# The last norm of an expert layer: all rows normed without the last expert, its 64 rows normed alone and stored by an indirect DMA

**Profile.** How to read it: one execution, slowest core, us unless ns; L and a number is a source line. 1 busy time by engine, 2 the same in 40 slices (tenths; PEclk the granted TensorE clock), 3 DMA queues, 4 the chain that set the end, 5 groups by cost and what they waited for, 6 DMA issues and landing times.

```text
span 1250.1 us, 13617 instructions
## 1 busy us (share of the span) xinstructions
PE 1167.7 (93%) x5780; PEld 588.4 (47%) x5780; DVE 258.4 (21%) x485; ACT 194.3 (16%) x355; POOL 137.9 (11%) x69
## 2 busy tenths in 40 slices
PE   8999999999999999998899889988997998899996
PEld 6887778888733433432243324323432432243332
DVE  3032557627600010010001000200110020002013
ACT  4244444142000000010000001000000000000021
POOL 4454334331002000000000000000000000000001
PEclk9999999999999999999999999999999999999999
DMA  9432222247799999999999999999999999999996
GB/s 374 177 135 80 92 96 105 115 186 329 299 380 428 431 412 430 426 435 434 431 427 434 433 431 430 434 432 428 434 431 432 429 434 432 430 427 428 427 428 254
DMA packets 28068, 444.65 MB, mean 356 GB/s; under 512 B 4480, under 2 KB 4864, under 8 KB 9728
## 3 DMA queue, kind: packets, MB, share of 16 engines
q1 hardware_dynamic: 25728, 441.89, 83.9%
q10 hardware_dynamic: 2304, 2.24, 0.5%
HBM read 442.02 MB, written 2.10 MB: 355 GB/s over the span
## 4 chain that ended last, share of the span: by engine, by line
PE 65%; DMA 30%; DVE 2%; ACT 1%; issue 1%; POOL 0%; SPq 0%; DVEq 0%; POOLq 0%; ACTq 0%
DMA ring<-in_w_exp 30%; PE bank L1317 17%; PE bank L1365 14%; PE bank L1188 5%; PE bank L1279 4%; PE bank L829 3%; PE bank L831 3%; PE bank L834 3%; PE bank L1013 1%; PE bank L1015 1%; PE bank L1014 1%; PE bank L1247 1%; PE bank L818 1%; PE bank L1349 1%; PE bank L969 1%
## 5 line engine op out<-in xcount | busy, mean ns | idle before, releaser
L1317 PE MATMUL bank<-ring,yt 128*64 128x512 f32 x2000 | 450.3, 604 | 43.5 <-DMA ring<-in_w_exp 43.4
L1317 PEld LDWEIGHTS bank<-ring,yt 128*64 128x64 f32 x2000 | 145.4, 139 | 337.1 <-issue 287.7
L1365 PE MATMUL bank<-ring,yt 128*64 128x512 f32 x944 | 214.2, 607 | 21.5 <-DMA ring<-in_w_exp 16.6
L1365 PEld LDWEIGHTS bank<-ring,yt 128*64 128x64 f32 x944 | 68.0, 139 | 146.8 <-issue 130.3
L1717 DVE TENSOR_TENSOR work<-bank,work 128x512 f32<-128x512 f32 x32 | 22.1, 692 | 378.0 <-PE bank L1317 378.0
L767 ACT ACTIVATE work<-bank 128x512 f32<-128x512 f32 x32 | 19.1, 597 | 484.5 <-PE bank L1317 484.5
L552 POOL TENSOR_SCALAR stat<-stat 128x1 f32<-128x1 f32 x4 | 2.5, 618 | 832.5 <-ACT work L808 832.4
L541 POOL TENSOR_TENSOR piece<-ring,piece 128x1024 fp32r<-128x1024 f32 x31 | 74.3, 2397 | 91.2 <-ACT piece L597 91.2
L1728 DVE TENSOR_TENSOR xT<-bank,xT 128x512 f32<-128x512 f32 x56 | 38.7, 692 | 137.1 <-PE bank L1279 137.1
L1188 PE MATMUL bank<-yt,res 128*128 128x128 f32 x512 | 60.0, 276 | 0.0
L1188 PEld LDWEIGHTS bank<-yt,res 128*128 128x128 f32 x512 | 58.4, 192 | 0.8 <-issue 0.8
(11 more groups left out here) (246 smaller groups left out, 1072.7 us busy)
## 6 DMA issues: line engine op xcount, KB each, us to landing
ring<-in_w_exp SPq DMA_DIRECT2D x66, 4096.0 KB, 29.9
ring<-in_w_exp SPq DMA_DIRECT2D x39, 2048.0 KB, 29.1
ring<-in_dense SPq DMA_DIRECT2D x12, 2048.0 KB, 7.8
ring<-in_w_exp SPq DMA_DIRECT2D x6, 3072.0 KB, 28.3
ring<-in_w_exp SPq DMA_DIRECT2D x14, 1024.0 KB, 28.0
ring<-in_x_turned SPq DMA_DIRECT2D x4, 512.0 KB, 6.6
ring<-in_dense SPq DMA_DIRECT2D x4, 512.0 KB, 9.2
res<-in_na_bias SPq DMA_DIRECT2D x1, 2048.0 KB, 27.1
```

The lines of the kernel that those rows point to most:

```text
L1317: mm = nc.tensor.matmul(bank[2 * g + n % 2][64 * c:64 * c + 64, :], xeT[:, kk, 64 * e:64 * e + 64], exp_rhs(j, first, k, c), start=kk == 0 ...
L1365: mm = nc.tensor.matmul(bank[5][64 * n:64 * n + 64, :], hidT[:, s, 64 * c:64 * c + 64], exp_rhs(j, first, s, n), start=(g, c, s) == (0, 0, ...
```

**Starting point.**

| what | value |
| --- | --- |
| median of 3 runs | 1252.83 us (1252.2 to 1253.14) |
| profiled execution, span | 1250.1 us |
| TensorE busy | 1167.7 us (93%) |
| VectorE, ScalarE, GpSimd busy | 258.4, 194.3, 137.9 us |
| DMA over the span | 444.65 MB, 356 GB/s |
| chain that ended last | TensorE 65%, DMA 30%, VectorE 2%, ScalarE 1%, issue 1% |

**Reference program.**

```python
def expert_choice_moe(x, w_router, w_gate, w_up, w_down):
    cap = EC_CAPACITY_FACTOR * S // N_EXPERTS          # 64 rows for each of 16 experts
    affinity = softmax(einsum('bsd,de->bse', x, w_router), axis=-1)
    gates, idx = lax.top_k(jnp.swapaxes(affinity, 1, 2), cap)
    xe = gather rows idx of x
    hid = silu(einsum('becd,edf->becf', xe, w_gate)) * einsum('becd,edf->becf', xe, w_up)
    ye = einsum('becf,efd->becd', hid, w_down) * gates[..., None]
    return zeros((S, D)).at[idx].add(ye)               # a row can be chosen by several experts

def reference(x, mem, ...):
    x = layer_norm(DN_ALPHA * x + hybrid_mixer(x, ...), ln1_g, ln1_b)
    x = layer_norm(DN_ALPHA * x + memory_cross_attention(x, mem, ...), ln2_g, ln2_b)
    x = layer_norm(DN_ALPHA * x + expert_choice_moe(x, ...), ln3_g, ln3_b)
    return x
```

**Patch.** Every row's base (residual, all experts but the last) is normed and stored while the last expert still runs. The 64 rows of the last expert are laid out from `y_acc` into the PSUM bank of its down projection by one-hot matmuls, 64 rows in two halves of 512 columns on 128 partitions; the down projection adds to them there, with the gate already in the hidden values. Their statistics are joined over the two halves by a small matmul, they are normed alone, and GpSimd stores them by an indirect DMA over the rows stored before, after those stores have landed. The norm's gain and bias come in as single rows ahead of the experts' loop and are spread over the partitions by GpSimd. The row numbers and gates of the 64 rows come from small matmuls with the one-hot matrix. The core of the diff:

```diff
+    c[:, C_HALF_ROW:C_HALF_ROW + 2 * TT:2] = 2 * (P * np.arange(TT)[None, :] + i[:, None])
+    c[:, C_HALF] = i // 64
...
-        last_y = [ye[:, 512 * e:512 * e + 512] for e in range(2)]
+        last_y = ye[:, 0:512]
+        last_rows, last_g, last_b = work[:, 2048:2560], work[:, 2560:3072], kv[:, 512:1024]
+        half_sum = kv[:, 1024:1152]
+        of_token = cst[:, C_HALF_ROW:C_HALF_ROW + 2 * TT].rearrange("p (t n) -> p t n", t=TT)
+        ln3_rows = [work[0:1, 2048:3072], kv[0:1, 1024:2048]]
...
+            for row, to in zip((ln3_g, ln3_b), ln3_rows):
+                sp.dma_start(to, row).then_inc(ln_in, 16)
...
-            for a, row in enumerate((ln3_g, ln3_b)):
-                sp.dma_start(ln[:, a, :], row.to_broadcast([P, D])).then_inc(ln_in, 16)
-            for t in range(TT - 1):
+            for t in range(TT):
                 sp.wait_ge(normed, 2 * TT + t + 1)
                 sp.dma_start(out[0, P * t:P * t + P, :], y_acc[:, t, :]).then_inc(stored, 16)
-            for a in range(2):
-                sp.wait_ge(normed, 3 * TT + a)
-                cols = slice(512 * a, 512 * a + 512)
-                sp.dma_start(out[0, S - P:S, cols], y_acc[:, TT - 1, cols]).then_inc(stored, 16)
-            sp.wait_ge(stored, 16 * (TT + 1))
+            sp.wait_ge(stored, 16 * TT)
+            sp.wait_ge(rows_stored, 16)
...
-            for t in range(TT):
-                last_inverse_std(t)
+            pool.wait_ge(ln_in, 32 * 3)
+            for a in range(2):
+                nc.gpsimd.partition_broadcast(ln[:, a, :], ln3_rows[a]).then_inc(ln_spread, 1)
+            for n in range(2 * TT, 3 * TT):
+                inverse_std(n)
+            pool.wait_ge(half_stats, 1)
+            nc.gpsimd.memset(row_rstd, 0.0).then_inc(half_set, 1)
+            pool.wait_ge(half_set, 2)
+            pool.wait_ge(row_var_ready, 1)
+            nc.gpsimd.tensor_tensor(row_rstd, row_var, neg_half, ALU.pow).then_inc(row_rstd_ready, 1)
+            pool.wait_ge(slots_kept, 1)
+            pool.wait_ge(row_gained, 1)
+            nc.gpsimd.memset(var_eps, 0.0).then_inc(half_set, 1)
+            pool.wait_ge(half_set, 3)
+            pool.wait_ge(stored, 16 * TT)
+            pool.wait_ge(rows_normed, 1)
+            nc.gpsimd.indirect_dma_start(out.rearrange("o s (n c) -> (o s n) c", n=2),
+                                         bass.IndirectOffsetOnAxis(ap=half_row[:, 0:1], axis=0), last_rows, None)\
+                .then_inc(rows_stored, 16)
...
-                        nc.scalar.activation(last_y[e], bank[5][:, :], ACT.Copy).then_inc(last_ye, 1)
+                        nc.scalar.activation(last_y, bank[5][:, :], ACT.Copy).then_inc(last_ye, 1)
+                        act.wait_ge(ln_spread, 2)
+                        for a, to in enumerate((last_g, last_b)):
+                            for n in range(2):
+                                h = slice(64 * n, 64 * n + 64)
+                                nc.scalar.activation(to[h, :], ln[h, a, 512 * n:512 * n + 512], ACT.Copy).then_inc(ln_halved, 1)
...
-            keep_silu(LAST, 1, 0)
-            act.wait_ge(last_kept, 2 * TT)
-            for t in range(TT):
-                if t:
-                    act.wait_ge(parts_summed, t)
-                nc.scalar.activation(junk, y_acc[:, t, :], ACT.Copy, scale=-1.0 / D, accum_out=minus_parts[:, t:t + 1])\
-                    .then_inc(parts_summed, 1)
-            keep_hidden(LAST, 1, 0, last_hidT[0])
-            keep_silu(LAST, 1, 1)
-            keep_hidden(LAST, 1, 1, last_hidT[1])
-            act.wait_ge(exp_used, LAST * CPP + CPP)
-            nc.scalar.activation(last_y[1], bank[5][:, :], ACT.Copy, accum_out=last_y_sum).then_inc(last_ye, 1)
-            act.wait_ge(parts_summed, TT)
-            for t in range(TT):
-                act.wait_ge(last_gained, t + 1)
-                if t:
-                    act.wait_ge(squared, t)
-                nc.scalar.activation(junk, tile_psum(t), ACT.Square, bias=minus_mean(t), accum_out=row_sq(t)).then_inc(squared, 1)
+            for g in range(2):
+                keep_silu(LAST, 1, g)
+                keep_hidden(LAST, 1, g, last_hidT[g])
...
+            def find_slots():
+                pe.wait_ge(gates_set, 1)
+                for n in range(2):
+                    for t in range(TT):
+                        mm = nc.tensor.matmul(pv[1][64 * n:64 * n + 64, 0:2], pick[:, t, 1, :], of_token[:, t, :],
+                                              start=t == 0, stop=t == TT - 1)
+                mm.then_inc(slots_found, 1)
...
-            def start_tile(t, halves=(0, 1)):
-
-                for n in halves:
-                    nc.tensor.matmul(two[TILE_BANKS[t]][:, n, :], ident, y_acc[:, t, 512 * n:512 * n + 512],
-                                     start=True, stop=False)
+                    mm = nc.tensor.matmul(pv[n][:, :], scat[h, t, :], last_y[h, :], start=True, stop=True)
+                mm.then_inc(last_mixed, 1)
+
+            def lay_rows():
+                for n in range(2):
+                    for t in range(TT):
+                        mm = nc.tensor.matmul(bank[5][64 * n:64 * n + 64, :], pick[:, t, 1, :],
+                                              y_acc[:, t, 512 * n:512 * n + 512], start=t == 0, stop=False)
+                mm.then_inc(rows_laid, 1)
...
-                                                  exp_rhs(j, False, s, n), start=(g, c, s) == (0, 0, 0),
+                                                  exp_rhs(j, False, s, n), start=False,
...
-                start_tile(2)
...
-                start_tile(3, (0,))
-                pe.wait_ge(last_ye, 2)
-                for t in range(TT):
-                    mm = nc.tensor.matmul(bank[5][:, t:t + 1], last_scat[1][:, t, :], last_y_sum, start=True, stop=True)
-                mm.then_inc(means_summed, 1)
-                for t in range(TT):
-                    if t == TT - 1:
-                        pe.wait_ge(means_kept, 1)
-                        start_tile(t, (1,))
-                    last_scatter(1, t, [bank[2 * TILE_BANKS[t] + n] for n in range(2)], start=False).then_inc(tile_done, 1)
+                pe.wait_ge(half_sum_set, 1)
+                pe.wait_ge(half_stats, 1)
+                nc.tensor.matmul(bank[4][:, 0:2], half_sum, half_mv, start=True, stop=True).then_inc(halves_joined, 1)
...
-                                start_tile(0)
+                                lay_rows()
                             if last and j == CPE + 5:
                                 turn_hid(0)
-                                start_tile(1)
...
+            def norm_sums(t):
+                for a in range(2):
+                    link(nc.vector.bn_stats(bn[:, a, :], y_acc[:, t, 512 * a:512 * a + 512]))
+                norm(y_acc, t, 2 * TT + t)
...
+                def keep_slots():
+                    dve.wait_ge(slots_found, 1)
+                    nc.vector.tensor_tensor(half_row[:, :], pv[1][:, 0:1], cst[:, C_HALF:C_HALF + 1], ALU.add)
+                    nc.vector.tensor_copy(slot_gate, pv[1][:, 1:2]).then_inc(slots_kept, 1)
+
+                def set_half_sum():
+                    a, b = ident[:, 0:64], ident[:, 64:128]
+                    a, b = (bass.AP(v.tensor, v.offset, [list(v.ap[0]), [0, 2], [1, 64]]) for v in (a, b))
+                    dve.wait_ge(ln_spread, 2)
+                    link(nc.vector.tensor_tensor(half_sum.rearrange("p (a n) -> p a n", a=2), a, b, ALU.add))
+                    nc.vector.tensor_scalar(half_sum, half_sum, 0.5, None, ALU.mult).then_inc(half_sum_set, 1)
...
+                        if e and last:
+                            nc.vector.scalar_tensor_tensor(hid[g], bank[2 * g + 1][:, :], slot_gate, silu[g], ALU.mult, ALU.mult)\
+                                .then_inc(hid_ready, 1)
+                        else:
+                            nc.vector.tensor_tensor(hid[g], bank[2 * g + 1][:, :], silu[g], ALU.mult).then_inc(hid_ready, 1)
                         if e and last and g == 0:
                             add_last(3)
+                            dve.wait_ge(rows_laid, 1)
+                            dve.wait_ge(ln_spread, 2)
+                        if e and last:
+                            for t in range(2 * g, 2 * g + 2):
+                                norm_sums(t)
...
-            def last_gain(t):
-                dve.wait_ge(tile_done, t + 1)
-                nc.vector.scalar_tensor_tensor(y_acc[:, t, :], tile_psum(t), minus_mean(t), ln[:, 0, :], ALU.add, ALU.mult)\
-                    .then_inc(last_gained, 1)
-
-            def last_shift(t, cols=slice(0, D)):
-                row = y_acc[:, t, cols]
-                dve.wait_ge(last_gained, t + 1)
-                dve.wait_ge(last_rstd[t], 1)
-                nc.vector.scalar_tensor_tensor(row, row, rstd(t), ln[:, 1, cols], ALU.mult, ALU.add).then_inc(normed, 1)
-
-            dve.wait_ge(parts_summed, TT)
-            dve.wait_ge(means_summed, 1)
```

(108 more changed lines are left out.)

**Outcome.** Faster: a run takes 0.66% less time than it did.

The kernel after takes 1245.35 us, the median of 4 runs (1243.52 to 1246.13), the kernel before 1252.61 us (1252.2 to 1253.14): a ratio of 0.9934, 95% interval 0.9923 to 0.9946. That is 7.26 us less. The profiled execution took 1245.72 us with a span of 1243.3 us.

The account below looks back on a forecast made before the run. Weights at about 430 GB/s pace the last experts; last matmul near 1232.9, tile stores known at 1238.5, plus 4.5 us of indirect store ends at 1243, 7 us earlier. Predicted 1246.0 us, range 1243.3 to 1250.5.

Parts of the forecast that it names:

- The tail: From last matmul to the end, 16.2 us before; forecast about 4 us for the 64 rows, 4.5 for the indirect store.
- The weights bind the last down projection: Last pair of experts: weights at about 430 GB/s set the pace, so the last matmul ends near 1232.9, 1 us earlier.
- The row matmuls cost what the identity matmuls cost: On TensorE, lay_rows takes the place of the first two identity groups at about equal cost.
- Four norms are done near 1226: VectorE, some 4.5 us per tile: two ahead of the second hidden product at 1216.4, two behind, done near 1226, off the path.
- The stores are known 1.5 us after the rows are normed: Four tile stores behind the weights end at 1236.8, known at 1238.5 with 1.7 of completion; 64 rows ready at 1237.
- The rival, stores that take bandwidth from the weights and a slow scattered store: Matmuls 4.9 us later and some 10 us for GpSimd's scattered store, together ending near 1255; slower had chance 0.09.

**Why the prediction was right, and which steps of it missed.**

The prediction said 1246.0 us, 7 us less, because the norm of the four tiles would leave the tail behind the last matmul. The measured 1245.35 us (ratio 0.9934) bear this out. The main cause: 13.7 us of scatter and norm for four full tiles left the tail, 3.7 us of norm for 64 rows took their place, and the end of the stores behind it grew from 2.5 to 4.5 us. That is 7.9 us of tail. It is shown by putting part of it back: with the norms of only two of the four tiles behind the last matmul, everything else as changed, the kernel took 1253.9 us (ratio to the kernel before 1.0006), and its profile was 9.7 us longer from the same event. That this equals the time before is chance, as these two norms run one after another and the old four were shared over three engines. With gain and bias spread early by GpSimd and the old norm kept, the kernel took 1253.91 us against 1253.12 for the kernel before in the same runs (ratio 1.0, 0.9991 to 1.001): no gain.

Below, chunk 16 is the fifth 2 MB chunk of the last expert's gate and up, chunks 20 to 23 are its down projection. Times of the two profiles are compared from chunk 16's first matmul, at 1197.89 before and 1199.63 after.

- **The tail.** Before, 16.2 us passed from the last matmul to the end; after, 8.3. This step held, by 3.7 us for the norm of 64 rows (about 4 were forecast) and 4.4 us for the indirect store (4.5 forecast). The 4.5 was a guess that no row of the kernel before priced, so that it came out is luck: the 4.4 us are 0.9 ahead of the store's instruction, 3.0 from issue to landing and 0.5 behind.
- **The weights bind the last down projection.** It was to end 1 us earlier, at 1232.9. The weights did bind it, TensorE waiting 1.0 us for their last part until 1233.94. Measured from the first matmul of chunk 16 it ended 0.6 us earlier (35.39 against 35.99 us); on the clock it ended at 1235.02, because the stream of weights came 1.74 us later in that execution. The spans of 23 further runs of the kernel before lie 3.0 us apart.
- **The row matmuls cost what the identity matmuls cost.** The one-hot matmuls that lay out the 64 rows were to cost about as much as the two groups of identity matmuls in whose place they stand. This step failed. The matmul group of chunk 18 began 12.78 us behind chunk 16's (1212.41 and 1199.63), before 11.39 (1209.28 and 1197.89): 1.4 us more. It cost next to nothing, since TensorE had waited 1.10 us for chunk 20, which is now used up: chunk 20's matmuls began 19.70 us behind chunk 16's (at 1219.33, without a wait) instead of 19.58. Chunk 18's group in the timeline before:

```profile
1209.28 7.09 PE L1317 MATMUL bank<-ring,yt 128*64 128x512 f32 x32
```

- **Four norms are done near 1226.** They were done at 1229.8, which from chunk 16 is 30.2 us instead of 28.1. Each took 4.8 us rather than 4.5: the sum had its own terms wrong, as two statistics of 0.7, gain and shift of 1.28 each and about 1 of waits make 5.0. The first began at 1208.50, when the row matmuls were done, and the second pair had to wait for the last expert's second hidden product, 1.4 us later than before for the same reason. They stayed ahead of the last matmul by 5 us, so this miss cost nothing.
- **The stores are known 1.5 us after the rows are normed.** This step was mis-sized: the stores landed at 1238.86 and the rows were normed at 1238.74, a tie. The sum had added 1.7 us for completion to an end of transfer reckoned from the pace at which weights land, which holds that time already: the last weights had landed by 1233.94 and the stores 4.9 us later, their 2 MB at the weights' 430 GB/s and nothing on top. From chunk 16's matmuls the weights had landed after 34.3 us, 34.0 forecast, and the stores after 39.2, 40.6 forecast. The late stream of the profiled execution hid this. That 1243 was forecast for a span of 1243.3 is therefore partly luck: 1.7 us too little in one term and 1.4 too much in another.
- **The rival, stores that take bandwidth from the weights and a slow scattered store.** Its second half, some 10 us for GpSimd to write that store, did not come: the instruction took 1.31 us. Nor did the first, because SyncE issues both stores and weights and the stores stay behind the weights in its queue. With the same four stores issued by ScalarE it came at the rival's price: the last weights took 37.4 us to land instead of 32.6, the last matmul ended 4.9 us later, measured from chunk 16, and the kernel took 1250.56 us. The Trainium skill, DMA: Bandwidth & Descriptors, section on queues, rings and completion order, says that a DMA engine takes turns between the queues that it has work for, and that SyncE and ScalarE each have one of their own; the trace of that run agrees, by those 4.8 us (37.4 less 32.6).

**What to carry to other kernels.**

When only a few rows depend on the last result, norm and store all rows without it while the last weights stream, and finish those few alone: here 7.9 us of a 16.2 us tail went. It paid to put the early stores in the same queue as the loads that the critical engine waits for, and behind them; in ScalarE's queue the same stores took back 5 of the 7 us. Lay two traces against each other from one event near the end, since their streams had drifted apart by 1.7 us here.

**What was not expected of the hardware.**

- GpSimd's one-column power took 1.52 to 1.56 us while VectorE ran the gain of a full tile on SBUF beside it, and 0.55 us in the tail, where VectorE's gain read PSUM. Each long one ended 0.40 to 0.46 us behind the end of the gain beside it (the first at 1212.00, the gain at 1211.54), as it would if it started only when that gain was done; no run tried this.
- GpSimd spread a row of 1024 fp32 values over 128 partitions in 1.30 us, but the first spreading began 9.7 us behind the instruction before it, put down by the profile to no wait (8.7 us with the old norm kept). In that gap stand the kernel's wait for the two rows, which SyncE had issued at 401.94 and 402.33, and two MODIFY_POOL_CONFIG instructions of GpSimd's sequencer at 408.9 and 409.0; how it divides between them is not shown. With the broadcast loads in place of the spreading, the wait for them ended at 415.8. It was off the path, some 750 us ahead of the first use.

```profile
1210.27 1.27 DVE L1481 SCALAR_TENSOR_TENSOR xT<-xT,stat,ln 128x1024 f32<-128x1024 f32 x1
...
1210.44 1.56 POOL L542 TENSOR_TENSOR stat<-stat 128x1 f32<-128x1 f32 x1 [789.31 <-DVE stat L1476]
...
1222.14 1.52 POOL L542 TENSOR_TENSOR stat<-stat 128x1 f32<-128x1 f32 x1 [5.38 <-DVE stat L1476]
```

```profile
418.65 1.30 POOL L565 PARTITION_BROADCAST ln<-work  x1 [9.68 <-issue]
419.83 1.30 POOL L565 PARTITION_BROADCAST ln<-kv  x1
```
